# Loading the second group's rows beside the modulation weights, and its transposes behind the first product

### What does this kernel compute?

```python
mod = silu(c) @ w_ada + b_ada                       # shift, scale, gate
h = rmsnorm(x, norm_g) * (1 + scale) + shift
a, ga, u, v, gb, ma, mb = split(h @ w_in)           # nine 512-column sections
y_a = fourier_branch(a) * silu(ga)                  # 2-D DFT, real part, per-group linear map
y_b = sgu_branch(u, v) * silu(gb)                   # position mixing in chunks of 128
merged = sigmoid(ma) * (y_a @ w_pa) + sigmoid(mb) * (y_b @ w_pb)
y = rmsnorm(x + gate * (merged @ w_out), final_g)
```

### What does the change do?

Row block 0 is now loaded after weight block 1, row block 1 after weight block 2, and so on, so that seven of the first eight row blocks are issued before the last weight block has landed. Section 0 waits for weight block 7 instead of 6, behind the roots of the first four row blocks. The first quarter transposes its next group after one product instead of two. TensorE runs 64 products with an unused result behind the modulation's transposes, and ScalarE squares row blocks 4 and 5 before the first modulation.

```diff
+    def group_turn(rd, q):
+
+        return 1 if (rd, q) == ("A1", 0) else 2
...
+        def keep_busy(n):
+
+            p = bank("idle", n)
+            held[(turn[0] - 1) % 8] = None
+            for i in range(n):
+                pe.matmul(p[:, 0:128], lhsT=identb_sb, rhs=F_sb, start=True, stop=True)
...
         def a_quarter(rd, f, q):            # TensorE; the same line in ScalarE's and VectorE's program
             for j in range(4):
-                if j == 2:
+                if j == group_turn(rd, q):
                     a_transposes(rd, q + 1)
...
         ins.then_inc(*up("mt"))
+        keep_busy(64)
...
+        squares("A1", 2)                    # ScalarE
         act.wait_ge(*at("gtab"))
         modulated("A1", 0, *a_group("A1", 0))
-        for n in (2, 3, 4):
-            squares("A1", n)
+        squares("A1", 3)
+        squares("A1", 4)
...
-        pool.wait_ge(*at("wa6"))
+        pool.wait_ge(*at("mh"))
+        row_rstd("A1", 0)
+        row_rstd("A1", 1)
+        pool.wait_ge(*at("wa7"))
         section(0)
-        pool.wait_ge(*at("mh"))
-        for n in range(5):
+        for n in range(2, 5):
             row_rstd("A1", n)
...
-        a_loads("A1", 4)
         for dst, src in ((badaT_sb[:], b_adaT), (ngT_sb[:], norm_gT), (id3_sb[:], ident3), (F_sb, Fm)):
             sp.dma_start(out=dst, in_=src.ap()).then_inc(*up("tab", by=16))
-        sp.wait_ge(*at("wa7"))
-        a_loads("A1", 8)
+        for i, kc in enumerate((1, 2, 3, 4, 5, 6, 6, 7)):
+            sp.wait_ge(*at("wa%d" % kc))
+            a_loads("A1", i + 1)
```

### What did one profiled run look like?

One profiled execution on the slowest core, in us unless ns is written; L12 is line 12 of the kernel. 1 busy time (PEld: TensorE's weight loads), 2 busy tenths in 40 slices (PEclk: granted clock), 3 DMA queues, 4 the chain that ended last, 5 costly groups with the idle time before them and its releaser, 6 DMA issues.

```text
span 1229.8 us, 19227 instructions; the slowest of 8 cores (1223.3 to 1229.8 us)
## 1 busy us (share of the span) xinstructions
PE 1188.0 (97%) x6013; PEld 563.3 (46%) x6128; DVE 719.0 (58%) x1148; ACT 475.1 (39%) x821; POOL 305.3 (25%) x393
## 2 busy tenths in 40 slices
PE   5799999999999999999999999999999999999997
PEld 0254544444444455545444444444444444444443
DVE  0385496565666679858656445554557565455534
ACT  1384332323323378745333234334233332342322
POOL 0132122611221232201612212212217113122111
PEclk9899999999999999999999999999999999999999
DMA  8899896234574469557321513213364324133121
GB/s 276 255 269 176 197 168 184 71 118 140 154 190 137 154 224 299 195 176 155 89 84 69 138 52 103 86 52 103 94 127 114 112 70 137 52 93 96 52 86 69
DMA packets 91264, 166.57 MB, mean 135 GB/s; under 512 B 39834, under 2 KB 52506, under 8 KB 90014
## 3 DMA queue, kind: packets, MB, share of 16 engines
q1 hardware_dynamic: 80750, 138.98, 35.7%
q0 software_dynamic: 9120, 17.96, 9.6%
q10 hardware_dynamic: 1296, 8.40, 2.0%
HBM read 143.41 MB, written 31.47 MB: 142 GB/s over the span
## 4 chain that ended last, share of the span: by engine, by line
PE 87%; DMA 5%; DVE 2%; issue 2%; SPq 2%; ACT 1%; POOL 0%; ACTq 0%; DVEq 0%; POOLq 0%
PE ps L498 42%; PE ps L587 13%; PE ps L523 7%; PE ps L513 7%; PE ps L452 6%; PE ps L487 6%; DMA arena<-w_ada 3%; PE ps L431 2%; DMA arena<-xA 1%; PE ps L459 1%; SPq L1627 1%; PE ps L574 1%; SPq L1711 1%; PE ps L534 1%; DMA Gd<-arena 1%
## 5 line engine op out<-in xcount | busy, mean ns | idle before, releaser
L498 PE MATMUL ps<-arena 128*128 128x512 bf16 x2629 | 596.1, 379 | 3.6 <-ACT arena L829 0.5
L498 PEld LDWEIGHTS ps<-arena 128*128 128x128 bf16 x2688 | 261.9, 98 | 311.6 <-issue 1.8
L1477 POOL TENSOR_TENSOR arena<-arena 128x512 bf16<-128x512 bf16 x84 | 117.5, 1399 | 275.7 <-DVE arena L1157 274.2
L587 PE MATMUL ps<-arena 128*128 128x512 bf16 x755 | 170.1, 379 | 0.7
L1154 DVE TENSOR_TENSOR arena<-ps,arena 128x512 bf16<-128x512 f32 x96 | 66.2, 690 | 167.8 <-PE ps L513 167.8
L869 ACT ACTIVATE arena<-arena 128x1024 bf16<-128x1024 f32 x47 | 49.7, 1057 | 211.3 <-DVE arena L1181 211.2
L1436 POOL TENSOR_TENSOR stat<-stat,eps_sb 128x1 f32<-128x1 f32 (+1 forms) x113 | 31.1, 275 | 400.5 <-ACT arena L869 296.7
L587 PEld LDWEIGHTS ps<-arena 128*128 128x128 bf16 x768 | 75.0, 98 | 90.5 <-issue 0.6
L845 ACT ACTIVATE arena<-ps 128x512 bf16<-128x512 f32 x96 | 57.1, 594 | 143.1 <-PE ps L498 124.5
L1181 DVE TENSOR_TENSOR arena<-ps,arena 128x512 f32<-128x512 f32 x96 | 64.8, 688 | 64.5 <-PE ps L587 64.4
L513 PE MATMUL ps<-arena 128*128 128x512 bf16 x372 | 96.9, 379 | 2.1 <-DVE arena L1139 1.5
(11 more groups left out here) (95 smaller groups left out, 1094.2 us busy)
## 6 DMA issues: line engine op xcount, KB each, us to landing
arena<-xB SPq DMA_DIRECT2D x96, 512.0 KB, 4.7
arena<-xA SPq DMA_DIRECT2D x48, 512.0 KB, 6.3
yu<-arena SPq DMA_DIRECT2D x47, 512.0 KB, 2.9
arena<-w_ada SPq DMA_DIRECT2D x24, 512.0 KB, 4.8
arena<-w_in POOLq DMA_DIRECT2D x9, 1024.0 KB, 14.1
arena<-w_ada ACTq DMA_DIRECT2D x8, 1024.0 KB, 23.7
Gd<-arena SPq DMA_DIRECT2D x48, 128.0 KB, 4.9
arena<-Gd SPq DMA_DIRECT2D x12, 512.0 KB, 8.5
```

The source lines that it names most:

```text
L498: ins = pe.matmul(p[:], lhsT=w_in_sb[:, sec, kc, c * 128:(c + 1) * 128], rhs=hT[:, kc, :], start=(kc == 0), stop=(kc == 7))
L587: ins = pe.matmul(p[:], lhsT=mg(T)[:, d, j * 128:(j + 1) * 128], rhs=w_out_sb[:, d, half * 512:(half + 1) * 512], start=(d == 0), stop=(d ...
L1477: pool.tensor_tensor(out=m, in0=m, in1=sig(d, 1), op=ALU.add).then_inc(*up("mg_pool", T, d))
```

### How long did it take before?

| | |
|---|---|
| time, median of 3 runs | 1230.35 us (1230.35 to 1230.59) |
| the profiled execution's time | 1231.3 us |
| its span, core 4 (all cores 1223.3 to 1229.8) | 1229.8 us |
| TensorE busy | 1188.0 us, 97% |
| VectorE, ScalarE, GpSimd busy | 719.0, 475.1, 305.3 us |
| DMA | 166.57 MB, mean 135 GB/s |
| chain that ended last | PE 87%, DMA 5%, DVE 2%, issue 2%, SP's queue 2% |

### Did it help?

The edit hardly moved the run time (+0.3%).

The changed kernel takes 1234.65 us (median), the kernel before, run beside it, 1230.59 us. The ratio is 1.003, 95% interval 1.002 to 1.004: slower by about 4 us. The profiled execution's slowest core is core 6 with 1234.3 us, 4.5 us more than the slowest core of before.

A forecast was written before the change was run, and what follows sets the result against it. TensorE and, until about 139 us, the DMA engines were taken to bound the kernel. A 3.8 us earlier third product, capped by the DMA chain at about 3 us, gave 1230.35 - 3.2 = 1227.2 us, range 1222.5 to 1231.5.

The forecast's parts named there:

- the section's way: Section 0, from issue to first product: 14.7 us as before, shared with rows, landing near 55 us, 3.5 us later.
- the third product's 60.5 us: TensorE's third product of the first projection: if the filler products hold the clock, near 60.5 us, 3.8 us earlier.
- The rows were in time: At TensorE's first products: nothing waits for rows any more; before, the second group's transposes stood at 60.85 us.
- The last weight block: Modulation weights: with four row blocks (2 MB) moved among them, the last lands near 41 us instead of 38.6.
- The cap near 140 us: TensorE's wait for a DMA chain at 139.25 us (1.09 us): chain some 3 us earlier, lead of about 3 us kept.
- The way to the other side: Section lands near 57 us, TensorE idle then at half clock, third product near 68 us: 1234 us; chance of slower 0.13.

### Why was the prediction wrong?

Section 0 is the block of `w_in` that releases TensorE's first product; its way is the time from its issue to that product. The prediction was a gain of 3.2 us to 1227.2 us, range up to 1231.5 us; measured was a loss of about 4 us, ratio 1.003 (1.002 to 1.004), 1234.65 us.

**The main cause** is that section 0 was put behind the row blocks in the order of issue: TensorE could use it at 59.9 us instead of 51.5 us and stood 10.7 us for it. Put alone into the kernel before, that one move took 1234.0 us, ratio 1.003 (1.0018 to 1.0043), the same loss; taken back alone from the changed kernel, it left 1229.47 us, 0.9991 (0.9981 to 1.0002): the section's way was still 18.2 us there, but it was issued 3.6 us earlier. With the section left as late, and only the waiting rows issued behind it instead of 0.7 us ahead, the time was 1230.11 us, 0.9996 (0.9986 to 1.0006).

**The step that failed is the section's way.** The prediction took the 14.7 us of before, "shared with rows as it will be again", behind an issue near 41 us, and so had the section in use near 55 us (its two terms add up to 55.7). It was 20.4 us, in use at 59.9 us. Before, the section had a head start of 1.9 us on the rows, and 1.49 MB of rows went beside it; in the change the rows were queued 0.7 us ahead, and 4.44 MB went. The section itself took 7.3 and 7.0 us of all 16 engines. So 14.7 us was no price of a section that shares all the way but one of a section that first went alone: from 40 to 43 us it moved 249 of its 528 packets beside one packet of rows. In the change 258 packets of rows moved in those 3 us and none of the section, and later the section went at half the pace, 407 packets beside 405 of rows from 46 to 56 us. The Trainium skill, page "DMA: Bandwidth & Descriptors", section "Queues, rings and completion order", says that each engine takes turns between the queues that have work. The trace agrees once both move packets, 407 beside 405; what the order of issue decided is which of the two had the engines alone until then.

**The filler did not hold the clock,** on which the third product's 60.5 us hung. The 64 products ended at 49.2 us; after 10.7 us without work the first product ran at half clock, 3.57 us for 8 matmuls against 1.89 us. With row blocks 8 and later held back until the section had landed, the section came 2.0 us after the filler and the first product ran in 1.89 us; the filler's use thus hangs on the section as well. Its worth by itself was not tried.

**The rows were in time, as forecast:** TensorE waited neither for the eight row blocks nor for the second group's transposes. The last weight block, forecast near 41 us, had landed by 38.9 us, as in the kernel before (38.6 us), so the section was issued at 39.5 us; the issue was earlier than forecast, and the whole error lies in the way.

**The cap near 140 us was there, but TensorE was not free behind it.** The prediction let a wait for a DMA chain at 139.25 us limit the lead, and had TensorE busy from there to the end. With the section back at its old place, TensorE on the slowest core led by 3.1 us at the end of the stage and by 2.0 us behind the wait near 140 us, released there by VectorE; then it waited 2.3 us at 543.6 us for Fourier data, where the slowest core of before waits for none, and the lead was gone. So even without the mistake the forecast gain of 3.2 us was too large: the ratio of 0.9991 makes it about 1 us, and the interval (0.9981 to 1.0002) includes no change at all. In the changed kernel the wait for Fourier data took 2.2 us, at 548.5 us. Whether it comes from the DMA engines' half idle stretch from 60 to 70 us (share 0.56, behind full row buffers) was not tried.

**The way to the other side was named and is what happened:** a section in use near 57 us on a TensorE at half clock, third product near 68 us, 1234 us; measured 59.9, 67.5 and 1234.65 us. It was given too small a chance, because the 14.7 us were carried over without asking what stood ahead of the section in the two orders. The view of the DMA queues in the kernel before would have told: from 40 to 43 us it shows 249 packets of the section and one of the rows, although SyncE had been issuing rows since 38.63 us.

### What carries over to other kernels?

A transfer's time under load belongs to its place in the order of issue: before carrying it over, see in the trace how long it had the engines alone, and what will be queued ahead of it in the new order. The load that releases the first product is issued ahead of loads that are needed later, even if by two microseconds. Filling a gap in the DMA engines early is worth only what a later wait for DMA leaves of it.

### What did the runs show of the hardware?

A section, read as float32 and written as 1.05 MB of bf16, took 7.0 us of all 16 DMA engines in the change, 7.3 us in the kernel before (49.5% of 14.7 us), with the late section alone (33.6% of 21.7 us) and with the rows issued behind it (51.6% of 14.2 us), and 7.7 us with row blocks 8 and later held back (64.9% of 11.8 us). The row blocks took 13.4 us for 4.44 MB in the change: per byte written the section is 2.2 times as dear, per byte read (2.1 MB) 1.1 times.

Once both queues moved packets, they moved about as many each: 407 of the section and 405 of the rows in 10 us of the change, 182 and 176 in 5 us of the kernel before, 400 and 401 in 10 us with the late section alone. A packet of the rows is the larger, so more bytes of rows moved (1.47 against 0.83 MB written in the change).

The queue issued second moved its first packets some 4 to 5 us after its issue in these three kernels, and the other had the engines alone until then. So a short head start weighed much: 0.7 us ahead, the rows moved 4.44 MB during the section's way; 1.9 us behind, 1.49 MB; 3.2 us behind, 1.28 MB. Why the first packets took so long is not shown by these traces. At its old place among the changed loads, the section's came within 3.6 us, though rows were under way.

TensorE's first product after the filler took 1.89 us behind 2.0 us without work, and 3.57 us behind 4.1, 4.5 and 10.7 us without work.
